# Seven-product down projection: some block sums go from VectorE to GpSimd, one goes earlier, and two products change places

**Profile.** One profiled execution on the slowest core, in us unless ns is written; L12 is line 12 of the kernel. 1 busy time (PEld: TensorE's weight loads), 2 busy tenths in 40 slices (PEclk: granted clock), 3 DMA queues, 4 the chain that ended last, 5 costly groups with the idle time before them and its releaser, 6 DMA issues.

```text
span 2587.4 us, 36668 instructions
## 1 busy us (share of the span) xinstructions
PE 2530.3 (98%) x14020; PEld 2053.6 (79%) x14020; DVE 1249.0 (48%) x2511; ACT 533.9 (21%) x1167; POOL 621.1 (24%) x519
## 2 busy tenths in 40 slices
PE   8999999999999999999999999999999999999999
PEld 5857899986699998644667766888888875899999
DVE  3024168751325887313645763654541235434775
ACT  1132122112212220212531001222200223212220
POOL 0010135200202540001432221223230004332543
PEclk9989999999999999999999999999999997999999
DMA  6322255743234555220013562121222130244442
GB/s 240 130 98 85 111 193 192 264 181 135 109 130 163 187 223 224 69 88 25 1 58 135 223 255 109 68 98 68 107 90 78 66 116 1 80 165 163 163 187 107
DMA packets 39826, 335.31 MB, mean 130 GB/s; under 512 B 3856, under 2 KB 10128, under 8 KB 22416
## 3 DMA queue, kind: packets, MB, share of 16 engines
q1 hardware_dynamic: 39696, 333.50, 34.6%
HBM read 332.44 MB, written 1.05 MB: 129 GB/s over the span
## 4 chain that ended last, share of the span: by engine, by line
PE 89%; DVE 4%; DMA 3%; POOL 2%; issue 1%; ACT 1%; DVEq 0%; SPq 0%; POOLq 0%; ACTq 0%
PE PS L757 24%; PE PS L557 20%; PE PS L1017 6%; PE PS L1508 5%; PE PS L2672 5%; PE PS L1690 4%; PE PS L1326 4%; PE PS L2713 3%; PE PS L1678 2%; PE PS L2248 2%; PE PS L1337 2%; PE PS L1349 2%; DMA slot<-in_weights 2%; PE PS L432 1%; PE PS L738 1%
## 5 line engine op out<-in xcount | busy, mean ns | idle before, releaser
L557 PE MATMUL PS<-XN,slot 128*128 128x256 f32 (+1 forms) x1184 | 296.8, 411 | 0.8 <-DVE XN L496 0.8
L757 PE MATMUL PS<-SQ,slot 128*128 128x128 f32 (+1 forms) x1984 | 294.3, 301 | 2.3 <-DVE slot L853 2.3
L757 PEld LDWEIGHTS PS<-SQ,slot 128*128 128x128 f32 x1984 | 268.1, 191 | 15.4 <-DVE slot L853 2.6
L557 PEld LDWEIGHTS PS<-XN,slot 128*128 128x128 f32 x1184 | 224.5, 190 | 69.9 <-issue 42.5
L757 PE MATMUL PS<-XN,slot 128*128 128x128 f32 (+1 forms) x1664 | 250.0, 301 | 0.0
L557 PE MATMUL PS<-arena,slot 128*128 128x256 f32 x1088 | 238.4, 382 | 9.8 <-DMA slot<-in_weights 9.8
L557 PEld LDWEIGHTS PS<-arena,slot 128*128 128x128 f32 x1088 | 208.1, 191 | 38.8 <-issue 10.0
L757 PEld LDWEIGHTS PS<-XN,slot 128*128 128x128 f32 x1664 | 226.1, 192 | 10.7
L880 DVE SCALAR_TENSOR_TENSOR arena<-PS,small,arena 128x255 f32<-128x255 f32 (+2 forms) x352 | 174.8, 543 | 45.3 <-ACT arena L824 44.4
L824 ACT ACTIVATE arena<-PS,small 128x256 f32<-128x256 f32 (+1 forms) x176 | 105.3, 616 | 378.4 <-DVE PS L913 240.1
L1467 POOL TENSOR_SCALAR probs<-probs,pair_rec 128x512 f32<-128x512 f32 (+2 forms) x64 | 88.2, 1383 | 248.7 <-DVE pair_rec L1435 248.7
(11 more groups left out here) (281 smaller groups left out, 3775.2 us busy)
## 6 DMA issues: line engine op xcount, KB each, us to landing
slot<-in_weights SPq DMA_DIRECT2D x85, 2048.0 KB, 7.8
arena<-in_mod SPq DMA_DIRECT2D x96, 512.0 KB, 3.5
slot<-in_weights SPq DMA_DIRECT2D x16, 2816.0 KB, 10.0
slot<-in_weights SPq DMA_DIRECT2D x24, 1536.0 KB, 6.8
slot<-in_weights SPq DMA_DIRECT2D x6, 1024.0 KB, 4.9
slot<-in_weights SPq DMA_DIRECT2D x2, 2176.0 KB, 8.5
arena<-in_c SPq DMA_DIRECT2D x3, 1024.0 KB, 10.2
small<-in_small SPq DMA_DIRECT2D x1, 2685.0 KB, 18.6
```

The source lines that it names most:

```text
L557: mm = pe.matmul(o, l, r, start=k == 0, stop=k == len(terms) - 1, skip_group_check=True)
L757: mm = pe.matmul(PS[:, bank, 0:h], lhs[:, k * P:(k + 1) * P], rhs(k), start=first and k == 0, stop=last and k == 3, skip_group_check=True)
```

**Timings so far.**

| | us |
|---|---|
| median of three runs (lowest, highest) | 2591.09 (2589.19, 2591.46) |
| the profiled execution | 2589.19, span 2587.4 |
| TensorE matmul busy | 2530.3 (98%) |
| VectorE busy | 1249.0 (48%) |
| GpSimd busy | 621.1 (24%) |
| matmuls of the down products (L1017) on the chain that ended last | 6% of the span |

**Computes.**

```python
def conv_ffn_2(h, lp):
    u = h @ lp["w_up"]                       # 1024 -> 2 x 2816
    u = conv(u, lp["conv_w"]) + lp["conv_b"] # along the tokens, each channel by itself
    a, v = jnp.split(u, 2, axis=-1)
    return (jax.nn.silu(a) * v) @ lp["w_down"]   # 2816 -> 1024

x = x + gt2 * conv_ffn_2(modulate(x, lp["g_norm2"], sh2, sc2), lp)
```

**Patch.** Four things change. t3 (b22 - b12) is computed by GpSimd instead of VectorE, in both stages. In b1 s3 of pair 0 is computed by GpSimd, as it was in b0. In b1 t1 is computed by VectorE before the taps of the last hidden tile instead of behind them. TensorE takes p6 ahead of p7, and the order of the PSUM banks follows.

```diff
-        def vector_up_seven(dve, s, norm, segs):
+        def vector_up_seven(dve, s, norm, segs, early=None):
...
                 dve.tensor_tensor(PS[:, 7, 0:h], U3[:, 0:h], PS[:, 6, 0:h], ALU.subtract)\
                     .then_inc(*w_tick(s, VD, "c21", i, turn))
+                if early and turn is None and i == FM - 1:
+                    early(dve)
...
-        D_ORDER = ["p1", "p2", "p5", "p7", "p6", "p4", "p3"]
+        D_ORDER = ["p1", "p2", "p5", "p6", "p7", "p4", "p3"]
...
                 product("p5", D_S1[p % 2], lambda k: d_tile(t1, k)).then_inc(*tick(TD, d, "p5", p))
-                pe.wait_ge(*of(d, "s3", p))
-                pe.wait_ge(*of(d, "t3"))
-                product("p7", s3, lambda k: d_tile(t3, k)).then_inc(*tick(TD, d, "p7", p))
                 pe.wait_ge(*of(d, "s2", p))
                 pe.wait_ge(*of(d, "t2"))
                 product("p6", a11, lambda k: d_tile(t2, k)).then_inc(*tick(TD, d, "p6", p))
                 lend(d_bank(p, "p5"), (d, "x12", p))
                 lend(d_bank(p, "p6"), (d, "u2", p))
+                pe.wait_ge(*of(d, "s3", p))
+                pe.wait_ge(*of(d, "t3"))
+                product("p7", s3, lambda k: d_tile(t3, k)).then_inc(*tick(TD, d, "p7", p))
...
+        def vector_down_first(dve, s, n):
+            h, d = n // 2, f"d{s}"
+            (b11, b12), _ = d_hidden(n)
+            dve.wait_ge(*of(s, "h", PAIRS - 1, "last"))
+            dve.tensor_tensor(d_token_sums(n)[0][0][2], b12, b11, ALU.subtract).then_inc(*tick(VD, d, "t1"))
+
         def vector_down_seven(dve, s, pairs, n, gate):
...
-            (b11, b12), _ = d_hidden(n)
-            dve.wait_ge(*of(s, "h", PAIRS - 1, "last"))
-            dve.tensor_tensor(t1[0][2], b12, b11, ALU.subtract).then_inc(*tick(VD, d, "t1"))
+            if n > T:
+                vector_down_first(dve, s, n)
             for p in range(pairs):
...
-                if p == 0 and n == T:
-                    dve.wait_ge(landed, value)
-                    dve.wait_ge(*of(d, "s1", p))
-                    dve.tensor_tensor(a21, a11, a21, ALU.subtract).then_inc(*tick(VD, d, "s3", p))
-                if p == 0:
-                    dve.wait_ge(*of(s, "h", FM - 1))
-                    for lo, hi, ap in t3:
-                        op = dve.tensor_tensor(ap, b22[:, lo:hi, :], b12[:, lo:hi, :], ALU.subtract)
-                    op.then_inc(*tick(VD, d, "t3"))
...
                 if p == 0:
                     dve.wait_ge(*of(d, "t1"))
+                    dve.wait_ge(*of(s, "h", FM - 1))
                     dve.tensor_tensor(t2[0][2], b22, t1[0][2], ALU.subtract).then_inc(*tick(VD, d, "t2"))
...
             pool.tensor_tensor(D_S1[p % 2], a21, a22, ALU.add).then_inc(*tick(GD, d, "s1", p))
-            if p == 0 and s == "b1":
-                return
             pool.wait_ge(*of(d, "s1", p))
             pool.tensor_tensor(a21, a11, a21, ALU.subtract).then_inc(*tick(GD, d, "s3", p))
...
         def gpsimd_down_seven(pool, s, pairs, n):
             d = f"d{s}"
-            pool.wait_ge(*of(d, "s4", 0))
+            (_, b12), (_, b22) = d_hidden(n)
+            pool.wait_ge(*of(s, "h", FM - 1))
+            for lo, hi, ap in d_token_sums(n)[2]:
+                op = pool.tensor_tensor(ap, b22[:, lo:hi, :], b12[:, lo:hi, :], ALU.subtract)
+            op.then_inc(*tick(GD, d, "t3"))
             for p in range(1, pairs):
                 gpsimd_down_sums(pool, s, p)
...
-                vector=lambda d: vector_up_seven(d, s, norm, segs),
+                vector=lambda d: vector_up_seven(d, s, norm, segs, (lambda e: vector_down_first(e, s, n))
+                                                 if early and n == T else None),
```

More of the change, by code:

```diff
@@ L1056, in add_to_x @@
                                                 op1=ALU.add)
-            (b11, b12), _ = d_hidden(n)
-            dve.wait_ge(*of(s, "h", PAIRS - 1, "last"))
-            dve.tensor_tensor(t1[0][2], b12, b11, ALU.subtract).then_inc(*tick(VD, d, "t1"))
+            if n > T:
+                vector_down_first(dve, s, n)
             for p in range(pairs):
-                slot, landed, value = d_slab(s, p)
-                a11, a12, a21, _ = d_quarters(slot)
+                slot, _, _ = d_slab(s, p)
+                a11, a12, _, _ = d_quarters(slot)
                 ps = {what: d_psum(p, what, h) for what in D_ORDER}
-                if p == 0 and n == T:
-                    dve.wait_ge(landed, value)
-                    dve.wait_ge(*of(d, "s1", p))
-                    dve.tensor_tensor(a21, a11, a21, ALU.subtract).then_inc(*tick(VD, d, "s3", p))
-                if p == 0:
-                    dve.wait_ge(*of(s, "h", FM - 1))
-                    for lo, hi, ap in t3:
-                        op = dve.tensor_tensor(ap, b22[:, lo:hi, :], b12[:, lo:hi, :], ALU.subtract)
-                    op.then_inc(*tick(VD, d, "t3"))
                 dve.wait_ge(*of(d, "p1", p))
```

**Estimate beforehand.** The prediction took TensorE to bound both down stages, with only 1.2 us of waits to win; +2 us for each stage gave 2591.1 + 4 = 2595 us, range 2590 to 2599.5.

**Effect.** Slower: a run takes 0.59% more time than it did.

The changed kernel took 2606.83 us (median of four runs, 2600.36 to 2607.9) against 2590.14 us of the kernel before (2588.18 to 2591.46). The ratio is 1.0059, with a 95% interval of 1.0041 to 1.0079, so it is slower by 0.4 to 0.8%. The medians differ by 16.7 us; the ratio stands for about 15. The profiled execution of the changed kernel took 2602.29 us, span 2600.5.

What follows compares the result with a forecast made beforehand.

Steps and rivals of the forecast that it cites:

- one chain: Both down stages: SBUF sums of VectorE and GpSimd hold each other up; in the second stage this chain grows by 3.1 us.
- the last hidden tile, made by GpSimd behind s1 and s3, was to come 2 us later: Second stage: GpSimd does s1 and s3 first, so the tile ends at 2520.1, some 2 us later; the second product needs it.
- The later pairs were to have slack: Pairs after the first: the forecast said they have slack and put no time on them.
- which VectorE can have in time: First stage, new order: p6 needs only s2 and t2, in time from VectorE; p7 has 4.8 us more for t3.
- The 2 us put on this stage: First stage: s4 and t4 stand behind t3 (about 6.3 us on GpSimd); p4 waits 0 to 4 us, put at +2.
- the strongest way to a slower end: GpSimd goes from hidden tile straight through t3; first-stage t2 comes 4.4 us late, second stage loses 4: 2599.5 us.
- 2 us for the second stage (b1): Second stage: the later hidden tile delays the second product; taking back t4's wait does not cover this, so +2 us.
- perhaps: First stage: s4 and t4 stand behind t3 and possibly also behind the next pair's s1; p4 then waits 0 to 4 us.

**Why the prediction was wrong.**

The prediction was 2595 us, 4 over the kernel before, in a range of 2590 to 2599.5; the measured median is 2606.83 us, 16.7 over the 2590.14 of the kernel before, or about 15 by the ratio of 1.0059. Its premise, that the SBUF sums of VectorE and GpSimd form one chain, held. The order of the sums in that chain, and what a wait of TensorE brings with it, it had wrong.

**The main cause is that t3 runs on GpSimd right beside VectorE's t2, and the two exclude each other.** With everything else of the change kept but GpSimd made to wait for s4 again, as it did before, the time was 0.51% over the kernel before with the whole of t3 on GpSimd, 0.13% with half of it and the rest left out, and -0.02% (interval -0.11 to +0.08%) with a sixteenth. Over that series t2 in b1 fell from 4.57 to 3.09 to 1.79 us, though its own work never changed. Part of the fall went through t4 in b0, for which TensorE waited 2.4, 1.6 and 0 us. With the whole of t3 on VectorE behind t2, and the wait for s4 put back, the kernel was 0.10% over (interval -0.02 to +0.22%). The Trainium skill (SBUF — State Buffer, section "Who interferes with whom") states that a VectorE instruction with two SBUF inputs contends with a GpSimd instruction that reads SBUF, through a shared pair of ports that is an exclusive lock; this trace agrees: in b1 of the changed kernel t2 ended 1.5 us after t3 did, against the 1.61 us that it takes alone.

What was right:

- The two engines' SBUF sums were counted as one chain, from durations such as 6.09 us for a GpSimd sum that takes 3.16 alone.
- In b1 the last hidden tile, made by GpSimd behind s1 and s3, was to come 2 us later. It ended 6.5 us behind the first product's start (2523.94 - 2517.46), before 4.5 (2517.85 - 2513.33).
- The later pairs were to have slack: the trace shows no wait of TensorE behind pair 0.

What failed:

- *For the first stage (b0): p6 needs only s2 and t2, "which VectorE can have in time".* GpSimd's t3 was ready with the hidden tile's end, ahead of t2, and its first piece of 2048 columns went through: t2 took 7.40 instead of 3.08 us, and TensorE waited 2.2 us for it. The 2 us put on this stage were for t4, and the wait for t4 was 0.7 us. The prediction had the late t2 only as the strongest way to a slower end, which with 4 us for the second stage gave 2599.5.
- *2 us for the second stage (b1).* That sum stopped at the late hidden tile (1.7 us of wait). It did not carry the chain on: t3 then stands ahead of t2 (3.1 us of wait), and GpSimd's two sums of pair 1, which had waited for s4 before the change, stand ahead of s4 and t4 (2.4 us). The prediction counted t3 at 3.16 us, but it did not put the sums in the order in which they become ready, and it had a sum of pair 1 in the way only for the first stage, as a "perhaps". b1 became 9.0 us longer.
- *TensorE's clock: the sum put nothing down for it.* Behind the waits of 2.2, 3.1 and 2.4 us the granted clock was 0.50 (1.2 GHz) for some 3 us. The next 38, 44 and 88 matmuls took 10.13, 6.56 and 11.72 us; as many of the same shape at a granted clock of 1.00 took 8.37 (with t3 on VectorE behind t2), 5.08 and 10.09 (both in the kernel before), so the lower clock cost 4.9 us. The kernel before shows 1.00 (2.4 GHz) over the same work. The Trainium skill (TensorE: Matmul & The Clock Gate, "Part 1: The HAM clock gate") states these two levels; the trace shows both, 0.50 and 1.00.

The account closes: TensorE's waits rose from 1.2 to 10.1 us, +8.9, and the lower clock took 4.9, together 13.8; the first pair of b0 and the whole of b1 became 14.1 us longer (5.1 and 9.0, from one profiled execution of each kernel). Of the waits and the lower clock behind them, t2 has 8.6 us (2.2 and 1.8 in b0, 3.1 and 1.5 in b1), t4 has 4.7 (0.7 in b0, 2.4 and 1.6 in b1) and the hidden tile 1.7; these 15.0 us less the 1.2 of before are the 13.8.

Of the other parts of the change, GpSimd's missing wait for s4 accounts for 3 us of the 14 by these lengths (with the wait put back alone they are 10.9 over the kernel before), though the whole times of the two kernels, 0.51 and 0.59% over, do not differ clear of their intervals. With t1 and s3 of b1 as before, and all else changed, 12.0 are left. Taking p6 ahead of p7 in the kernel before, with nothing else, cost 0.18% (0.08 to 0.27%), because t2 stands behind t3 there and TensorE waits for it (1.1 us in b0, 3.2 in b1); in the run with t3 behind t2 on VectorE it cost nothing that shows. The parts do not add up, since each shifts which sum meets which. Not tried: t3 on GpSimd with p7 still ahead of p6.

Not settled: in b0, where VectorE computes t4 in three pieces and GpSimd's s1 of pair 1 becomes ready at the first, s1 was let in between the first and second piece with the wait for s4 put back (4.34 us for s1), and behind all three in the kernel before (6.09 us). What decides that was not tried.

**What to carry to other kernels.**

Before elementwise work goes to an idle engine, write down what it will run beside, in order of readiness: here an SBUF sum on GpSimd beside VectorE's SBUF sums did not run in parallel, it added its whole, longer duration (3.16 instead of 1.61 us) to VectorE's chain. Put the sum that the next product needs first, and let side work wait for the last sum of the chain, even if an engine idles; the kernel that did both was 0.10% over the kernel before, the changed kernel 0.59%. Price a new wait of TensorE with what follows it, too: here another 4.9 us at the lower clock came behind 8.9 us of added waits.

**What the hardware showed that was not expected.**

- Where both engines had a sum waiting in b1 of the changed kernel, they alternated: t2, s4 and t4 each stood behind one GpSimd sum (t3, then s1 and s3 of pair 1) and lasted 4.57, 4.12 and 4.58 us instead of 1.61. In b0 of the kernel before they did not: two more pieces of t4 went ahead of a GpSimd sum that was already waiting, and it lasted 6.09 us instead of 3.16.
- A wait's length alone does not tell whether the clock falls. In b0, a wait of 2.2 us for t2 was followed by a granted clock of 0.50 in the changed kernel (38 matmuls took 10.13 us) and by 1.00 in the one with the wait for s4 put back (8.44 us).
